# A norm's projection run on x times the norm weight, with 1/rms multiplied in when the product leaves PSUM

### Which function is being tuned?

```python
def rmsnorm(x, g):
    y = x * lax.rsqrt(jnp.mean(x * x, axis=-1, keepdims=True) + EPS)
    return y * g
...
for layer in range(2):
    h = rmsnorm(x, attn_norm_g[layer])
    z = h @ w_in[layer]          # conv input and its gate, q/k/v of two attentions, branch gates
    y_a, y_b, y_c = conv_mixer(...), window_attention(...), neighbourhood_attention(...)
    merged = g_a * y_a + g_b * y_b + g_c * y_c
    x = x + merged @ w_o[layer]
    hf = rmsnorm(x, ffn_norm_g[layer])
    x = x + (swiglu(hf, w1, w3, w2) if layer % 2 == 0 else moe_swiglu(hf, ...))
```

### What was edited?

For the norms of both mixers and of the dense FFN, x times the norm weight is split into xg_hi and xg_lo (steps called lift), and g, and all f1 and f3 blocks of the FFN, run on those. 1/rms is copied from PSUM to SBUF, and VectorE multiplies the product of g and of f1 by it ahead of the sigmoid or silu; for f3 it multiplies the silu's output by it. g and f1_0 are cut into quarters of one piece, with the norm's steps between them. The other projections of a mixer run on normed h as before. The sums of layer 1's first norm and of the FFN's are folded first, as the very first norm's were. The last block of the FFN, f2_5, runs output tile by output tile instead of piece by piece. The first loads go x's first half, par, the first chunk of weights, x's second half, con; and TensorE starts with 30 small matmuls. Cut to its core:

```diff
@@ -119,6 +119,9 @@
+    if kind.startswith("quart"):
+        n = len(pieces(key)) // 4
+        return pieces(key)[int(kind[-1]) * n:(int(kind[-1]) + 1) * n]
     n = len(pieces(key)) // 2
...
@@ -163,11 +166,20 @@
     nxt = lambda g: do("turn", g) + (attend(g + 1) if g < 7 else [])
+    sums = do("square0", "rms1") + do("square1", "rms1") + do("fold", "rms1")
     if l == 0:
-        first = do("square0", "rms1") + do("square1", "rms1") + do("fold", "rms1") + do("sumsq0", "rms1")
+        first = do("lift0", "rms1") + do("quart0", "g") + do("quart1", "g") + do("lift1", "rms1") + sums + do("tables", "t5")
     else:
-        first = do("warm", 6) + [x for h in "01" for kind in ("square", "sumsq") for x in do(kind + h, "rms1")]
-    return (first + norm("rms1") + blk("g") + blk("bkv") + blk("a", *do("sums", "bks"), *do("roots", "bks"))
+        first = do("lift0", "rms1") + do("lift1", "rms1") + do("quart0", "g") + sums + do("quart1", "g")
+    first += (do("sumsq0", "rms1") + do("roots", "rms1") + do("quart2", "g") + do("spread", "rms1") + do("quart3", "g")
+              + do("norm", "rms1") + do("evac", "g"))
+    if l == 0:
+        last = (do("lift0", "rms2") + do("square0", "rms2") + blk("wo1") + do("lift1", "rms2") + do("square1", "rms2")
+                + do("fold", "rms2"))
+    else:
+        last = (do("square0", "rms2") + blk("wo1", *do("sumsq0", "rms2"))
+                + do("square1", "rms2") + do("warm", 6) + do("sumsq1", "rms2") + norm("rms2"))
+    return (first + blk("bkv") + blk("a", *do("sums", "bks"), *do("roots", "bks"))
             + do("spread", "bks") + do("norm", "bks") + blk("bq") + blk("cq", *do("sums", "bqs"), *do("roots", "bqs"), *attend(0),
...
@@ -176,20 +188,20 @@
             + do("lnmean", "lnmean") + blk("C1") + do("sums", "ln") + do("roots", "ln")
-            + blk("gA1", *do("spread", "ln"), *do("norm", "ln")) + blk("A0") + blk("A1") + blk("wo0")
-            + do("square0", "rms2") + blk("wo1", *do("sumsq0", "rms2"))
-            + do("square1", "rms2") + do("warm", 6) + do("sumsq1", "rms2") + norm("rms2"))
+            + blk("gA1", *do("spread", "ln"), *do("norm", "ln")) + blk("A0") + blk("A1") + blk("wo0") + last)
...
 STEPS = {l: steps(l) for l in range(DEPTH)}
-FFN_STEPS = [x for b in ffn_blocks() for x in block_steps(b[0])]
+FFN_STEPS = ([(f"quart{i}", (0, "f1_0")) for i in range(2)] + [("sumsq0", (0, "rms2")), ("roots", (0, "rms2"))]
+             + [("quart2", (0, "f1_0")), ("spread", (0, "rms2")), ("quart3", (0, "f1_0")), ("norm", (0, "rms2")),
+                ("evac", (0, "f1_0"))] + [x for b in ffn_blocks()[1:] for x in block_steps(b[0])])
...
     for l in range(DEPTH):
-        for kind, key in STEPS[l]:
+        for kind, key in STEPS[l] + (FFN_STEPS if l == 0 else []):
             if kind in ("sumsq0", "sums"):
...
@@ -293,6 +305,14 @@
+        xg_hi, xg_lo = act[:, 0:KT * S], act[:, KT * S:2 * KT * S]
+        rms_of = {(0, "rms1"): conv[:, 0:S], (0, "rms2"): sq[:, 0:S], (1, "rms1"): conv[:, 0:S]}
+        ffn_hi = lambda j: hhi[:, (j % 2) * PIECE:(j % 2 + 1) * PIECE]
+        ffn_lo = lambda j: hlo[:, (j % 2) * PIECE:(j % 2 + 1) * PIECE]
+
+        def lift_gain(key, k):
+            return pcol("attn_g" if key[1] == "rms1" else "ffn_g", key[0] * KT + k)
+
         Q = {"bq": 0, "bk": 4, "swap": 5, "cq": 6, "ck": 10}
...
@@ -399,10 +422,10 @@
-            for i in range(2):
+            def load_x(i):
                 sp.dma_start(xT[:, i * 1024:(i + 1) * 1024], A["xT"][:, i * 1024:(i + 1) * 1024]).then_inc(x_loaded[i], 16)
-                if i == 0:
-                    sp.dma_start(con[:, :], A["con"][:, 0:NKEEP]).then_inc(con_loaded, 16)
+
+            load_x(0)
             sp.dma_start(par[:, :], A["par"]).then_inc(par_loaded, 16)
...
@@ -412,6 +435,9 @@
                     c += 1
+                    if c == 1:
+                        load_x(1)
+                        sp.dma_start(con[:, :], A["con"][:, 0:NKEEP]).then_inc(con_loaded, 16)
...
@@ -519,8 +545,16 @@
                                            bias=eps64 if n == 1 else eps), key)
-                if key == (0, "rms1"):
-                    split_through(1)
+
+            def lift(key, half):
+
+                for k in range(4 * half, 4 * half + 4):
+                    if key == (0, "rms1"):
+                        sc.wait_ge(x_loaded[half], 16)
+                        sc.wait_ge(par_loaded, 16)
+                    else:
+                        x_ready.wait(sc, ((0, "rms2") if key == (0, "rms2") else (1, "rms1")) + (k // 2,))
+                    lift_hi.fire(sc.activation(tile(xg_hi, k), tile(xT, k), ACT.Copy, scale=lift_gain(key, k)), key + (k,))
...
@@ -535,12 +569,14 @@
                     return
+                aux_done.wait(sc, (key[0], key[1] + "'0"))
+                rb_ready.fire(sc.activation(rms_of[key], auxbank((key[0], key[1] + "'0"))[:, 0:S], ACT.Copy), key)
+                if key == (0, "rms2"):
+                    return
                 for i in range(4):
...
                               key + (i,))
-                    if key == (0, "rms1"):
-                        split_through(min(i + 1, LEAD - 1))
...
@@ -556,16 +592,21 @@
                             block_done(sc, (0, f"f2_{j - 2}"))
-                        g_hi.fire(sc.activation(act[:, (j % 2) * 2048:(j % 2) * 2048 + w], gates[:, PIECE:PIECE + w], ACT.Copy), j)
+                        g_hi.fire(sc.activation(ffn_hi(j)[:, 0:w], gates[:, PIECE:PIECE + w], ACT.Copy), j)
+                    return
+                if name == "g":
+                    g_scaled.wait(sc, l)
+                    act_evac.fire(sc.activation(gates[:, 0:PIECE], gates[:, 0:PIECE], ACT.Sigmoid), key)
+                    return
+                if name.startswith("f1"):
+                    j = int(name[3:])
+                    w = FFJ[j] * S
+                    f_scaled.wait(sc, j)
+                    act_evac.fire(sc.activation(gates[:, 0:w], gates[:, 0:w], ACT.Silu), key)
                     return
...
                 b0, b1 = banks(key)
-                if name == "g":
-                    if l:
-                        g_lo.wait(sc, len(FFJ) - 1)
-                    sc.activation(gates[:, 0:512], b0[:], ACT.Sigmoid)
-                    act_evac.fire(sc.activation(gates[:, 512:1024], b1[:], ACT.Sigmoid), key)
-                elif name in ("bq", "cq", "ck"):
+                if name in ("bq", "cq", "ck"):
                     base = Q[name] * S
...
@@ -647,11 +680,15 @@
                         square(key, int(kind[-1]))
+                    elif kind.startswith("lift"):
+                        lift(key, int(kind[-1]))
                     elif kind == "roots":
...
                         norm(key)
-                    elif kind.startswith("half"):
+                    elif key == (0, "g") and kind in ("quart0", "quart1"):
+                        split_through(1)
+                    elif kind.startswith("half") or kind.startswith("quart"):
                         split_through(half_pieces(kind, key)[-1] + LEAD - 1)
...
@@ -817,9 +854,15 @@
                 l, name = key
-                aux_done.wait(dv, (l, name + "'0"))
+                if key == (0, "rms2"):
+                    return
                 if name == "rms2":
+                    aux_done.wait(dv, (l, name + "'0"))
                     h_hi.wait(dv, (l, "m", 3))
+                    rb = auxbank((l, name + "'0"))[:, 0:S]
+                else:
+                    rb_ready.wait(dv, key)
+                    rb = rms_of[key]
                 def lo(i):
...
@@ -829,15 +872,28 @@
                         g = pcol("attn_g" if name == "rms1" else "ffn_g", l * KT + k)
-                        ins = dv.scalar_tensor_tensor(tile(merged, k), tile(xT, k), g, auxbank((l, name + "'0"))[:, 0:S],
+                        ins = dv.scalar_tensor_tensor(tile(merged, k), tile(xT, k), g, rb,
                                                       ALU.mult, ALU.mult)
...
                         lo(i - 1)
-                        if key == (0, "rms1"):
-                            split_through(i - 1)
                 if split_here:
                     lo(3)
+
+            def lift(key, k):
+
+                lift_hi.wait(dv, key + (k,))
+                lift_lo.fire(dv.scalar_tensor_tensor(tile(xg_lo, k), tile(xT, k), lift_gain(key, k), tile(xg_hi, k).bitcast(F32),
+                                                     ALU.mult, ALU.subtract), key + (k,))
+
+            def fold(key):
+
+                squared.wait(dv, key + (3,))
+                for w in (4 * S, 2 * S, S):
+                    ins = dv.tensor_tensor(big[:, 0:w], big[:, 0:w], big[:, w:2 * w], ALU.add)
+                    if w > S:
+                        own(ins)
+                folded.fire(ins, key)
...
@@ -868,11 +924,42 @@
                 last_f2 = name == f"f2_{len(FFJ) - 1}"
-                if key not in dve_evac.order and name[:2] not in ("wo", "A0", "A1") and not last_f2:
```

(122 more changed lines are left out.)

### Where does the old version spend its time?

How to read it: one execution, slowest core, us unless ns; L and a number is a source line. 1 busy time by engine, 2 the same in 40 slices (tenths; PEclk the granted TensorE clock), 3 DMA queues, 4 the chain that set the end, 5 groups by cost and what they waited for, 6 DMA issues and landing times.

```text
span 1760.0 us, 29249 instructions
## 1 busy us (share of the span) xinstructions
PE 1726.7 (98%) x10676; PEld 1526.7 (87%) x10676; DVE 1420.3 (81%) x1701; ACT 1220.3 (69%) x1521; POOL 46.7 (3%) x71
## 2 busy tenths in 40 slices
PE   7999999999999999999999999999999999999997
PEld 7989999999998999978888888888888888788886
DVE  5888865454558897689899899899899898898996
ACT  5587654444447865477778878877778787887784
POOL 1120000000002100000000000000000000000000
PEclk9999999999899999999999999999999999999998
DMA  9455554556354444379999999999999999999993
GB/s 317 154 156 161 170 179 147 180 173 194 115 168 147 152 151 155 109 275 372 353 338 374 342 343 384 334 352 373 343 346 365 339 359 369 333 370 346 337 380 143
DMA packets 206382, 470.59 MB, mean 267 GB/s; under 512 B 8048, under 2 KB 12448, under 8 KB 206304
## 3 DMA queue, kind: packets, MB, share of 16 engines
q1 hardware_dynamic: 203504, 462.89, 74.4%
q0 software_dynamic: 2688, 6.54, 1.6%
q10 hardware_dynamic: 112, 0.08, 0.0%
HBM read 468.42 MB, written 1.06 MB: 267 GB/s over the span
## 4 chain that ended last, share of the span: by engine, by line
PE 93%; DVE 3%; issue 2%; ACT 2%; DMA 0%; ACTq 0%; SPq 0%; DVEq 0%
PE bank L1240 28%; PE bank L1242 27%; PE bank L1241 27%; PE bank L1507 1%; DVE wlo L798 1%; PE bank L1495 1%; PE bank L1364 1%; PE bank L1317 1%; PE bank L1395 1%; ACT whi L695 1%; PE bank L1380 1%; PE bank L1333 1%; PE bank L1325 1%; PE bank L1533 1%; PE bank L1534 0%
## 5 line engine op out<-in xcount | busy, mean ns | idle before, releaser
L798 DVE TENSOR_TENSOR wlo<-raw,whi 128x1024 fp32r<-128x1024 f32 x878 | 1037.3, 1221 | 225.1 <-ACT whi L498 150.8
L695 ACT ACTIVATE whi<-raw 128x1024 fp32r<-128x1024 f32 x672 | 695.7, 1061 | 130.9 <-PE bank L1242 130.9
L1240 PE MATMUL bank<-whi,act 128*128 128x512 f32 x1344 | 531.1, 395 | 9.4 <-DVE wlo L798 7.6
L1242 PE MATMUL bank<-whi,act 128*128 128x512 f32 x1344 | 523.8, 390 | 0.0
L1241 PE MATMUL bank<-wlo,act 128*128 128x512 f32 x1344 | 523.8, 390 | 0.0
L1240 PE MATMUL bank<-hhi,whi 128*128 128x256 f32 x1200 | 344.7, 287 | 0.9 <-DVE wlo L798 0.4
L1241 PE MATMUL bank<-hlo,whi 128*128 128x256 f32 x1200 | 340.0, 283 | 0.0
L1242 PE MATMUL bank<-hhi,wlo 128*128 128x256 f32 x1200 | 340.0, 283 | 0.0
L1240 PEld LDWEIGHTS bank<-whi,act 128*128 128x128 f32 x1344 | 252.4, 188 | 67.3 <-DVE wlo L798 15.4
L498 ACT ACTIVATE whi<-raw 128x1024 fp32r<-128x1024 f32 x206 | 215.0, 1057 | 129.9 <-PE bank L1242 129.9
L1242 PEld LDWEIGHTS bank<-whi,act 128*128 128x128 f32 x1344 | 252.3, 188 | 53.5
(11 more groups left out here) (184 smaller groups left out, 1315.9 us busy)
## 6 DMA issues: line engine op xcount, KB each, us to landing
raw<-in_moe_w SPq DMA_DIRECT2D x336, 1024.0 KB, 7.2
raw<-in_w_in SPq DMA_DIRECT2D x50, 1024.0 KB, 5.1
raw<-in_ffn_w SPq DMA_DIRECT2D x33, 1024.0 KB, 5.1
raw<-in_w_o SPq DMA_DIRECT2D x8, 1024.0 KB, 5.1
raw<-in_wb_w_out SPq DMA_DIRECT2D x4, 1024.0 KB, 5.3
raw<-in_na_w_out SPq DMA_DIRECT2D x4, 1024.0 KB, 5.3
raw<-in_conv_w_out SPq DMA_DIRECT2D x4, 1024.0 KB, 5.5
bias<-bias_scratch POOLq DMA_DIRECT2D x16, 192.0 KB, 4.4
```

The costliest lines, as they stand in the source:

```text
L695: sc.activation(whi[:, s * PIECE:(s + 1) * PIECE], raw[:, r:r + PIECE], ACT.Copy).then_inc(hi_ready, 1)
L798: dv.tensor_tensor(wlo[:, w], raw[:, r:r + PIECE], whi[:, w].bitcast(F32), ALU.subtract).then_inc(lo_ready, 1)
L1240: pe.matmul(out, ahi, bhi, start=first, stop=False, skip_group_check=True)
L1242: return pe.matmul(out, alo, bhi, start=False, stop=last, skip_group_check=True)
```

### How long did it take before?

| | |
|---|---|
| time, median of 3 runs | 1759.74 us (1758.15 to 1760.1) |
| profiled execution, its span | 1760.0 us |
| busy share: TensorE, VectorE, ScalarE | 98%, 81%, 69% |
| chain of waits: TensorE's share | 93% |
| granted clock, 0 to 18.3 us, 264 to 280 us, 464 to 482 us | 1.00, 1.00, 0.72 |
| VectorE, 128x512 subtraction into hlo; 128x256 multiply into merged | 0.69 us, 0.47 us |
| ScalarE, square of 128x512 | 0.63 us |
| the fold of the squares at the start, three additions | 1.24, 0.70, 0.44 us |
| first norm's x: last of it landed | 7.73 us |

### What was predicted before the run?

TensorE was taken to bound the kernel. Gains of 5.8 us ahead of the dense FFN, 2 us into layer 1 and 1 us at the start made 8.8 us, for 1751 us, range 1743 to 1758.

### Did it help?

Run time went up by 0.55%.

The changed kernel takes 1769.71 us (1769.08 to 1770.22, 4 runs) against 1759.92 us (1758.15 to 1762.16, 4 runs) of the kernel before on the same chip: ratio 1.0055, 95% interval 1.0042 to 1.0067. It is 9.8 us slower, where 8.8 us less had been forecast.

The account below looks back on a forecast made before the run.

Parts of the forecast that it names:

- The norm ahead of the dense FFN: Gap of 7.3 us between wo1 and the first FFN matmul: f1_0's first two quarters cover the norm's work, 5.8 us gained.
- VectorE's extra multiplies in the FFN hide: In the FFN: VectorE's added multiplies fit in its idle time; no cost counted.
- From the FFN to layer 1's bkv: Norm before layer 1: some 12 of the 14.4 us ahead of g are spent again, 2 us gained.
- the 14.4 us gap: Kernel before, into layer 1: time from the last FFN product to the start of g, 14.4 us.
- The start: First norm: g begins near 11.5 instead of 18.31 us, but only 1 us is gained.
- Nearly all comes back, 1 us gained: First norm: g's third piece is split only after the roots and bkv waits for h, leaving 1 us.
- bkv waits 3 us more after g: Layer 1: bkv still needs normed h, so it starts 3 us later behind g.
- the one sentence on the other side: TensorE's clock falls unwarmed before g; start and layer 1 together cost 9 us more, 1760.5 us; chance of slower 0.05.
- the sum said 8.8: Whole kernel: gains at the FFN's norm, into layer 1 and at the start, 8.8 us together.

### Why was the prediction wrong?

**The main cause of the measured outcome.** The change makes TensorE wait idle, for 2.71 us in layer 0 and 2.83 us in layer 1, between g, which now runs ahead of the norm, and bkv, which still needs the normed h. The granted clock falls from 1.00 to 0.50 as bkv begins and stays there for 17.1 us in each layer, though TensorE is busy throughout: bkv takes 15.0 us for 8.4. From bkv's start to the add of the mixer's output to x that costs 7.9 us in layer 0 and 8.7 in layer 1 against the kernel before, 16.7 in all by the traces, more than the 5.5 us that the change brings with that wait kept warm. With nothing but 11 small matmuls put into that wait in both layers the kernel took 1754.68 us, 15.0 less than the 1769.71 of the changed kernel; with nothing but a 3 us pause at the same place the kernel before took 1780.84 us, 20.7 more.

The Trainium skill, in "TensorE: Matmul & The Clock Gate", section "What's actually happening", puts it as "the default state is throttled, and activity releases the throttle". The fall behind an idle stretch agrees (2.7 us idle, 0.50 from 34.1 us on). The release agrees in part only: uninterrupted matmuls ran 17.1 us at the lower level here, and the measurement decides.

**The norm ahead of the dense FFN: the mechanism was right.** The forecast said that f1_0's first half, on tiles finished long before, covers the add, the lift, the squares and the fold, for 5.8 us. From wo0's x add to the FFN's end the traces show 6.6 us gained. TensorE did stop for 1.38 us ahead of f1_0, which the forecast didn't have: f1_0 writes the two banks of wo1 and has to wait until x has been added from them. Against that stands 1.8 us in wo1 itself, which no longer carries half the sums of squares. That VectorE's extra multiplies in the FFN hide held too: no wait for them shows.

**From the FFN to layer 1's bkv: right within 1.4 us, by luck in part.** Forecast were a start of g 4.6 us after the last FFN product, since the third piece of g can be split only when f2_5 has finished, a wait of 3 us more inside g, and 3 us ahead of bkv, for 2 us gained in all. Between the starts of the last FFN matmul and of g's first lie 4.5 us, the wait ahead of bkv is 2.8 us, and 3.4 us are gained to the start of bkv. But the 14.4 us gap that the sum was taken from had a low stretch in it (467.4 to 477.7 us, clock 0.50), in which the 32 matmuls that sum the squares took 6.04 us. With only the two pauses put into the kernel before, the same 32 took 3.70 us and the gap was 3.1 us shorter. So, as an estimate from these two gaps, some 3 of the 3.4 us gained are the old kernel's low clock, which the forecast didn't take apart. The wait of 3 us inside g didn't show as idle time either: the first two quarters of g ran low up to 477.8 us and ended 0.2 us ahead of the fold of the squares. That low stretch cost nothing, as with small matmuls in all waits the way from the last FFN matmul to bkv was the same 22.6 us. The chain of the changed kernel shows the order that was read from the code (start, length, what; whi and wlo are ScalarE's and VectorE's split of g's third piece, xT the adds, act the lift):

```profile
468.21 1.06 ACT whi L524
469.30 1.23 DVE wlo L835
470.53 1.20 DVE xT L941 x2
471.72 0.86 DVE act L886 x2
```

**The start: wrong by 4.4 us.** "Nearly all comes back, 1 us gained" was the step; bkv starts 3.4 us later instead. g began at 11.59 us as forecast (11.5), its third quarter at 21.65. That quarter then ran at the lower clock (20.4 to 27.3 us, 0.51), and the wait for h stood behind it. With small matmuls in all waits around g, and so the clock at 1.00, bkv started at 31.11 us, 1.2 us later than in the kernel before: 2.2 us of the error are the clock. The other 2.2 us are work that stands between g and bkv and that the forecast hadn't added up row by row; the chain of the changed kernel has it (a split into high and low part, then the norm's multiplies and its low parts):

```profile
27.23 1.07 ACT whi L524
28.33 1.23 DVE wlo L835
29.55 1.58 DVE merged L875 x4
31.14 0.60 DVE hlo L852
31.74 0.79 DVE merged L875 x2
32.53 0.61 DVE hlo L852
```

**The step that failed.** The forecast counted each new wait by its length ("bkv waits 3 us more after g"), and there it failed: it gave the clock behind the wait no term in the sum; it stood in the one sentence on the other side. That sentence had the mechanism, a clock that falls in an unwarmed wait, but put its price at 9 us for the start and layer 1 together, on g's quarters and the new waits, which gave 1760.5 us; 1769.71 were measured. What follows bkv's wait in the two layers alone cost 16.7 us, and it is bkv and the start of the block behind it that run low, not only g. The trace before had the sign of it, a mean clock of 0.72 around a norm; what it did not show is that work as dense as bkv would run low for 17 us. With small matmuls in all waits around g and bkv the kernel took 1752.21 us, 7.9 less than the kernel before, where the sum said 8.8. The total comes near, its terms less so: 6.6 us at the dense FFN's norm for 5.8, 3.4 us into layer 1 for 2, some 3 of them from the old kernel's low clock, and 1.2 us lost at the start for 1 gained. That the sum nearly fits is luck in part.

**What stays open.** From layer 1's last x add to the end the difference falls from 10.0 to 8.3 us; the experts' part wasn't changed, and in the six traces it took between 1033.0 and 1034.7 us, also in kernels that differ only ahead of it. So this 1.7 us is no effect of the change that could be told from that spread. The gain ahead of the FFN is read from the traces, not from a run with that part alone.

### What carries over to other kernels?

A wait that TensorE didn't have before costs more than its length if nothing runs in it: ask what clock the block behind it gets, and for how long. When work is drawn ahead of a wait, the wait goes with it to the next block that still needs the old result; fill it with small matmuls in the same edit. Read the granted clock of the stretch as soon as TensorE's busy time goes up while its instructions go down. And read it in the kernel before too: a gap that a change is to hide may be long because the clock is low in it.

### What did the runs show of the hardware?

- A low stretch isn't ended by being busy as such. Behind a wait of about 3 us, bkv with two thirds of its matmuls 128 columns wide ran at 0.50 for 17.1 us in both layers, of the changed kernel and of the kernel before with a pause alone (33.4 to 50.5 us in layer 0). With those matmuls 256 wide, and with the two operands exchanged, the low stretch was 6.8 and 3.4 us long; whether the width or the exchange did it was not tried.
- A matmul of 128 columns in this fp32r form starts 0.11 us after the one before it, one of 256 columns 0.12 us (29.93 and 30.05 us, in g's last quarter): half the width saves almost nothing. At the lower level both take 0.21 us.
- The wide matmuls of g came back by themselves: the low stretch was 6.8 us long (20.4 to 27.3) around 2.56 us of idle in layer 0, and again 6.8 us (471.0 to 477.8) around 4.25 us in layer 1.
- The length of a low stretch isn't the same each time. With the same 2.56 us of idle ahead of g's third quarter it was 6.8 us long in the changed kernel and 3.4 us in two kernels with the same code up to there. Around the norm ahead of layer 1's g, where small matmuls run and TensorE waits 1.28 us, it was 10.2 us long in the kernel before and 3.4 us in the same kernel with the pauses.
